# Asking for both halves of the ring's tenth weight part before the first two gathers

**Trace summary.** How to read it: one execution, slowest core, us unless ns; L and a number is a source line. 1 busy time by engine, 2 the same in 40 slices (tenths; PEclk the granted TensorE clock), 3 DMA queues, 4 the chain that set the end, 5 groups by cost and what they waited for, 6 DMA issues and landing times.

```text
span 1088.4 us, 29460 instructions
## 1 busy us (share of the span) xinstructions
PE 1062.3 (98%) x13014; PEld 799.9 (73%) x13014; DVE 399.5 (37%) x723; ACT 324.1 (30%) x619; POOL 173.5 (16%) x159
## 2 busy tenths in 40 slices
PE   8999999999999999999999999999999999999996
PEld 7999999966666549899866666666666666666655
DVE  6336664378875543344722112112112111111121
ACT  6423332166775552222311111111111111111111
POOL 1001200699200000100011111111111111111111
PEclk9999999999999999999999999999999999999998
DMA  7356784000117467767899999999999999999993
GB/s 252 111 161 210 224 271 147 1 13 2 40 35 214 141 232 257 240 226 274 311 368 403 387 385 383 391 385 382 388 377 391 377 388 387 384 388 390 380 383 96
DMA packets 85816, 293.21 MB, mean 269 GB/s; under 512 B 13425, under 2 KB 44849, under 8 KB 60069
## 3 DMA queue, kind: packets, MB, share of 16 engines
q1 hardware_dynamic: 78277, 273.30, 67.2%
q0 software_dynamic: 7280, 17.58, 6.8%
q10 hardware_dynamic: 128, 0.39, 0.1%
HBM read 272.98 MB, written 42.87 MB: 290 GB/s over the span
## 4 chain that ended last, share of the span: by engine, by line
PE 87%; DMA 5%; DVE 4%; ACT 1%; SPq 1%; issue 1%; POOL 0%; DVEq 0%; POOLq 0%; ACTq 0%
PE bank L2794 28%; PE bank L2342 12%; PE bank L2579 8%; PE bank L2811 5%; PE bank L2815 5%; PE bank L2385 4%; PE bank L2819 4%; PE bank L2551 3%; DMA w_all<-in_w_up 3%; PE bank L2514 3%; PE bank L2423 3%; PE bank L2767 2%; DVE keep L1868 1%; SPq L1036 1%; PE bank L2660 1%; PE bank L2446 1%
## 5 line engine op out<-in xcount | busy, mean ns | idle before, releaser
L2794 PE MATMUL bank<-w_all,xeT 128*32 128x256 f32 x6144 | 338.4, 379 | 2.6 <-DMA w_all<-in_w_up 2.3
L2794 PEld LDWEIGHTS bank<-w_all,xeT 128*32 128x32 f32 x6144 | 229.2, 110 | 105.4 <-issue 4.3
L2811 PE MATMUL bank<-w_all,hT 128*32 128x256 f32 x744 | 166.4, 380 | 0.0
L2187 DVE TENSOR_TENSOR hid<-sgl,bank 128x384 f32<-128x384 f32 x32 | 27.5, 860 | 294.3 <-ACT sgl L1661 294.3
L2815 PE MATMUL bank<-w_all,hT 128*32 128x512 f32 x744 | 129.1, 595 | 0.0
L1868 DVE TENSOR_TENSOR_SCAN keep<-keep,unseen 128x1024 f32<-128x1024 f32 (+7 forms) x64 | 94.9, 1516 | 37.8 <-ACT keep L1428 37.7
L2342 PE MATMUL bank<-w_hi,xh 128*128 128x256 f32 x376 | 108.1, 287 | 0.0
L2342 PE MATMUL bank<-w_hi,xl 128*128 128x256 f32 x376 | 105.5, 281 | 0.0
L2342 PE MATMUL bank<-w_lo,xh 128*128 128x256 f32 x376 | 105.5, 280 | 0.0
L2811 PEld LDWEIGHTS bank<-w_all,hT 128*32 128x32 f32 x744 | 79.4, 110 | 26.3
L1661 ACT ACTIVATE sgl<-bank 128x384 f32<-128x384 f32 x32 | 15.7, 491 | 277.7 <-PE bank L2794 277.7
(11 more groups left out here) (300 smaller groups left out, 1502.6 us busy)
## 6 DMA issues: line engine op xcount, KB each, us to landing
w_all<-in_w_down SPq DMA_DIRECT2D x64, 1024.0 KB, 30.5
w_all<-in_w_gate SPq DMA_DIRECT2D x64, 1024.0 KB, 26.8
w_all<-in_w_up SPq DMA_DIRECT2D x64, 1024.0 KB, 29.7
k_scr<-in_cache_k SPq DMA_DIRECT2D x32, 256.0 KB, 3.4
v_scr<-in_cache_v SPq DMA_DIRECT2D x32, 256.0 KB, 3.4
pgk<-k_scr SPq DMA_DIRECT2D x32, 256.0 KB, 4.0
w_raw<-in_w_in SPq DMA_DIRECT2D x7, 1024.0 KB, 7.0
pgv<-v_scr SPq DMA_DIRECT2D x4, 1024.0 KB, 6.1
```

What stands on the lines that cost most here:

```text
L2794: lasts = [pe.matmul(pair_ps(i)[rows_of(q), g, :, :], xeT[i][:, k, rows_of(g)], pair_of(b, i, k, q), start=(k == 0 and g != 1), stop=(k == ...
L2811: return pe.matmul(y_right_ps(g), hT[:, ft, rows_of(g)], w[ft // 2][:, ft % 2, DA:D], start=first and g != 1, stop=ends, skip_group_check= ...
```

**Starting point.**

| quantity | value |
|---|---|
| time, median of 3 | 1090.51 us (1089.88 to 1091.22) |
| the profiled execution | 1090.2 us, its span 1088.4 us |
| TensorE busy / mean granted clock | 98% of the span / 0.997 |
| DMA share and rate, 600 to 1000 us | 1.02, 382 to 387 GB/s |
| last rows of `n_scr` stored | issued 535.30 us, 7.17 us until the next step of the chain |
| first gather issued / first transpose of its rows | 543.40 us / 548.33 us |
| `lidx` named by GpSimd (opens `s_ln`) | 545.93 us |
| `w_gate` of part 8 asked for | 546.74 us |
| last `w_up` half: issued / first product behind it | 1024.08 us / 1058.38 us |

**Task.**

```python
def hier_moe(h, w_group, w_expert, w_gate, w_up, w_down):
    ...
    xs = h_pad[row_tok].reshape(nblk, MOE_BLOCK, D)     # rows gathered by expert

    def expert_block(args):
        xb, e = args
        return (jax.nn.silu(xb @ w_gate[e]) * (xb @ w_up[e])) @ w_down[e]

    ys = lax.map(expert_block, (xs, blk_exp)).reshape(P, D)
    out = jax.ops.segment_sum(ys * row_w[:, None], row_tok, num_segments=T + 1)[:T]
    return out.astype(h.dtype)
```

**Change tried.** The second half of part 9 is asked for together with the first, right behind the wait for the output product. The three waits that stood ahead of it now stand only ahead of part 8.

```diff
             sp.wait_ge(s_wo, len(wsteps))
-            load_part(9, (0,))
+            load_part(9)
             sp.wait_ge(s_yl, 16)
             sp.wait_ge(s_lgp, NT)
             sp.wait_ge(s_ln, 2)
-            load_part(9, (1,))
             load_part(8)
```

**Effect.** Change in run time: +0.17%.

Over 22 executions of each kernel the time went from a median of 1091.8 us (1089.83 to 1093.35) to 1093.57 us (1091.2 to 1097.54). The ratio is 1.0017, 95% interval 1.0011 to 1.0023: 1.8 us slower.

A forecast was written before the change was run, and what follows sets the result against it. From about 549 us two nearly equal chains, weight stream and TensorE, were taken to bound the kernel. The longer of -0.7 us (stream) and 2.5 - 2.3 = +0.2 us (TensorE) gave 1090.7 us, 80% range 1089.0 to 1093.2.

The forecast's parts named there:

- the sum for TensorE's chain: At the kernel's end: experts starting 2.5 us late less 2.3 us of slack, so TensorE's chain ends +0.2 us later.
- The gather lands later: First gather, ahead of the experts: lands 1 to 3.6 us later than 4.9 us, most likely 2.5, beside 1 MB more.
- The start of the experts: After the first gather: TensorE starts the experts as much later as the gather lands, most likely 2.5 us.
- The slack of 2.3 us: At the very end TensorE waits three times for up weights, 2.3 us in all; its own chain is that much shorter.
- The stream lands 0.7 us earlier: Around the first two gathers: the half part fills 0.66 us of unused engines, so later weights land about 0.7 us earlier.
- the queue would hold enough behind it: After the gathers: the experts' delay does not starve the weight stream, as the queue holds several us of loads.
- The store of the last normalised rows does not move: Ahead of the first gather: this store ran beside a full queue already, so it should not move.
- The strongest way to the slower side: First gather takes the full contended time and more, 5 us late; TensorE ends 2.7 us later, at 1093.2 us.

The follow-up runs named there:

- the repeat: The changed kernel run once more, unaltered, for a second profile: 1092.74 us over 10 executions, ratio 1.0008 (0.9996 to 1.0021) against the kernel before.

**Why the prediction was wrong.**

The forecast was a change of +0.2 us to 1090.7 us, range 1089.0 to 1093.2. Measured were +1.8 us and 1093.57 us, just outside. The main cause of the loss is that the first expert's gather has 1 MB more of weights beside it and lands later, after 8.7 us in a repeat for 4.9 us before, so that the experts start later than TensorE's slack against the weight stream covers. The step that failed is the sum for TensorE's chain, a start of the experts 2.5 us late less 2.3 us of slack: the repeat measured 4.9 less 2.3, an end 2.6 us later, and in the median execution the slack covered less than 2.3 us.

- **The gather lands later: right in kind, small in size.** The forecast was 2.5 us late, from a landing of 4.9 us. The traces give a row by the bytes ahead of the gather: 3.7 us with the DMA engines idle, 4.9 and 6.6 with the bytes of before, 6.5, 8.7, 8.7 and 8.8 with 1 MB more. What the first two gathers had moved by 549 us tells the two groups apart without overlap: 0.50 to 0.52 MB with the bytes of before (three profiles), 0.24 to 0.39 MB with 1 MB more (four). Where as many bytes as before stood ahead of the gathers, with another half part moved back, the time was that of before (ratio 1.0000, interval 0.9990 to 1.0010); where the megabyte was asked for 10 us later but still ahead of the first gather, the loss was there (1.0013, 1.0001 to 1.0024). The two intervals overlap a little, so it is the pair of times together with the gathers' own rows that carries this. The Trainium skill, page "DMA: Bandwidth & Descriptors", section "Queues, rings and completion order", states that each DMA engine takes turns between the queues it has work for; the row of landings agrees in kind.
- **The start of the experts: 4.0 and 4.9 us late, where 2.5 was forecast.** This is the term that was sized too small. In the profiled execution of the changed kernel the first product began at 553.52 and in a repeat at 554.41, against 549.50. In the repeat 3.8 us came from the gather's landing and 1.1 from its later issue, which followed a stretch at half clock around 535 to 538 us. In the first profile the gather had landed at 551.1 us, and a train of warming matmuls at half clock held the start for the last 1.3 us.
- **The slack of 2.3 us: held in single profiles, not in the median.** The repeat fits: 4.9 us late, 1.9 us less of waiting at the end (2.3 to 0.4) and 0.4 us that other gaps gave back make the 2.6 us by which the last wait's product began later, and the span grew by 2.6. In all six profiles whose gathers had weights beside them, the second expert's transposes began 2.8 to 5.5 us later than in the profile of before and the span grew by 0.8 to 3.4 us, each time 2.0 to 3.0 us less. With the experts started later by a longer train of warming matmuls alone, the profiled execution, at full clock, lost 0.8 us for 2.8, yet the median lost 2.2. The 2.3 us had been read from one execution with a mean granted clock of 0.997 and 1090.2 us; 27 other executions of before averaged 0.9939 and had a median of 1092.09 us. A later gather or a stretch at half clock ahead of the experts eats the same slack. If what makes an execution of before end at its median of 1091.8 us, 1.6 us above the profiled one, is also a late start of its experts, which no trace shows, then such an execution has used all of the slack already; this is an estimate from the two times. The choice of that execution also put the forecast time some 1.3 us too low before the change was counted at all.
- **The stream lands 0.7 us earlier: given back.** The dip at 545 to 547 us was filled, DMA share 0.97 for 0.74. It was wrong that the queue would hold enough behind it: the experts freed ring places 4 us later, and between 558 and 561 us the engines stood idle for 1.07 us, more than the 0.66 us won.
- **The store of the last normalised rows does not move: right**, 7.0 us to landing for 7.2.
- **The strongest way to the slower side**, a gather 5 us late, TensorE's end 2.7 us later and a time of 1093.2 us, is near what the repeat's profile did (4.9 us and 2.6 us). That 1093.2 also lies near the median of 1093.57 is in part luck: the starting time was 1.3 us too low, and the median change was 1.8 us, not 2.7.

Was the clock a second cause? The profiles of the changed kernel show TensorE at 1.2 GHz at 535 to 538 and at 545 to 551.8 us, that of before does not. Such a stretch does not need the megabyte: both came also in the kernel with 3 MB fewer ahead of the gathers than before, the second while the DMA engines were idle. With the last train cut to 10 matmuls, so that it could not hold the start, the loss stayed (1.0025, 1.0015 to 1.0035), though at a lower mean clock, 0.9922 for 0.9952. The mean granted clock was 0.9935 (22) and 0.9939 (10) after, 0.9939 (27) and 0.9952 (17) before. At a mean clock of 0.995 or 0.996 the changed kernel's median was 1093.37 us (10 executions) and that of before 1092.25 us (6); a straight line fitted to time and clock over these 76 executions puts the change at 1.4 us at equal clock, with a standard error of 0.3, an estimate. So most of the loss is there without the clock. Yet the clock plays a part: 0.997 or more was reached by 11 of the 44 executions of before and by none of the 32 after. One way to it is seen, as TensorE's wait for a late gather: in the run with the short train the clock fell during a wait of 6.06 us. The Trainium skill, page "TensorE: Matmul & The Clock Gate", part "The HAM clock gate", says that the array's clock is halved when the engine has been idle, and this fall agrees. The stretches at 535 and 545 us came with TensorE busy all the time from 533 and from 543 us on, and what set them off was not found.

What stays open: one execution of each kernel was profiled, so how the gather's landing is spread in the kernel before (4.9 and 6.6 us are all there is behind those bytes), and how the 1.8 us of the median divide between the gather and its meeting with half-clock stretches, is not settled. The repeat's own interval, 0.9996 to 1.0021, does not exclude no change.

**What to carry to other kernels.**

A bulk load put into a dip of the DMA engines is not free when the dip is there because a small latency-bound transfer is under way: with 1 MB more beside it a gather of 384 KB went from 4.9 or 6.6 us to mostly 8.7, and everything behind it started later. Moving requests the other way costs too: with 3 MB more behind the gathers the gather landed in 3.7 us, but the stream went without those bytes and the kernel took 6.1 us longer. So the amount ahead of such a transfer is a size to tune, and in the one swap tried here it did not matter which part it was. Where two chains end within 2 or 3 us of each other, take their difference from several executions and not from one profile, and follow the late start forward to the next requests that it holds back.

**What the runs showed of the hardware.**

- The same indirect gather of 96 rows of 4 KB took 3.7 us with the DMA engines idle and, in three of four profiles, 8.7 to 8.8 with 1 MB more of weights queued than before (6.5 in the fourth). By the Trainium skill, page "DMA: Bandwidth & Descriptors", section "Anatomy of one DMA", a gather of this size is estimated at 2.0 us and 0.39 MB at 436 GB/s, 2.9 us; the idle case measured 3.7.
- The granted clock of TensorE fell to 0.50 for some 3 and some 7 us in and just ahead of trains of 128-column warming matmuls issued back to back: the 28 took 4.89 and 5.76 us, and 3.34 and 3.39 at full clock. The kernel after, its repeat and the kernel with the short last train give TensorE the same instructions up to 545 us; the first two had the stretch at 535 to 538 us and the third had not.
